# Softmax reciprocals in a hybrid decoder trunk: VectorE's reciprocal in place of ScalarE's logarithm and exponential

## What was changed

The pieces `pl` of ScalarE are gone. VectorE waits for its own add and makes the reciprocal of the same `dsum` buffer in place, within the piece `pd`. The signal `den` still comes from the add, so the next tile's denominators may start ahead of the reciprocal, and the multiply waits for the reciprocal's signal.

```diff
-    s_rec = signal("rec", [(g, t, f) for g, t in pieces("pl") for f in ("ln", "exp")])
+    s_rec = signal("rec", pieces("pd"))
...
-                elif kind == "pl":
-                    d = dsum[pieces("pl").index((g, i)) % 2]
-                    e.wait_ge(s_den.sem, s_den.at[g, i])
-                    e.activation(out=d[:], in_=d[:], func=AF.Ln).then_inc(s_rec.sem, 1)
-                    e.wait_ge(s_rec.sem, s_rec.at[g, i, "ln"])
-                    e.activation(out=d[:], in_=d[:], func=AF.Exp, scale=-1.0).then_inc(s_rec.sem, 1)
...
                                     op=ALU.add).then_inc(s_den.sem, 1)
+                    e.wait_ge(s_den.sem, s_den.at[g, i])
+                    e.reciprocal(out=dsum[n % 2][:], in_=dsum[n % 2][:]).then_inc(s_rec.sem, 1)
                 elif kind == "pn":
...
-                    e.wait_ge(s_rec.sem, s_rec.at[g, i, "exp"])
+                    e.wait_ge(s_rec.sem, s_rec.at[g, i])
```

## The computation

```python
def sink_attention(q, k, v, mask, sinks):
    s = jnp.einsum('...qhgd,...shd->...hgqs', q, k) * (HEAD_DIM ** -0.5)
    s = jnp.where(mask, s, NEG)
    sink = sinks.reshape(N_KV_HEADS, GROUP, 1, 1)
    m = jnp.maximum(jnp.max(s, axis=-1, keepdims=True), sink)
    e = jnp.exp(s - m)
    pr = e / (jnp.sum(e, axis=-1, keepdims=True) + jnp.exp(sink - m))
    return jnp.einsum('...hgqs,...shd->...qhgd', pr, v)

# the layer
proj = rmsnorm(x, g_pre_mix) @ w_in                 # q, k, v, u
attn = sink_attention(rope(q), rope(k), v, window_mask, sinks)
pooled = pool_mix(u)                                # trailing means, a linear map for each group
mix = concatenate([rmsnorm(attn), rmsnorm(pooled)]) @ w_out
x = x + rmsnorm(mix)
x = x + rmsnorm(square(relu(rmsnorm(x) @ w_up)) @ w_down)
x = x + sigmoid(x @ w_ple_gate + b) * (pe @ w_ple)
```

## Where the time went without the edit

| what | value |
| --- | --- |
| time, median of 3 runs | 908.22 us (906.96 to 908.60) |
| profiled execution: its slowest core | span 905.5 us, core 6 |
| spans of the 8 cores | 902.3 to 905.5 us |
| granted TensorE clock, mean by core | 0.949 to 0.957 |
| busy: TensorE, VectorE, ScalarE, GpSimd | 801.9, 441.9, 407.8, 388.6 us |
| chain that ended last: TensorE, VectorE, ScalarE | 75%, 8%, 5% |

### Its profile

One profiled execution on the slowest core, in us unless ns is written; L12 is line 12 of the kernel. 1 busy time (PEld: TensorE's weight loads), 2 busy tenths in 40 slices (PEclk: granted clock), 3 DMA queues, 4 the chain that ended last, 5 costly groups with the idle time before them and its releaser, 6 DMA issues.

```text
span 905.5 us, 17317 instructions; the slowest of 8 cores (902.3 to 905.5 us)
## 1 busy us (share of the span) xinstructions
PE 801.9 (89%) x5136; PEld 470.5 (52%) x5136; DVE 441.9 (49%) x908; ACT 407.8 (45%) x851; POOL 388.6 (43%) x452
## 2 busy tenths in 40 slices
PE   2655957799788999999899999899999899999987
PEld 0232522455345555655456555556665556668854
DVE  4773885589442053763454594335673324203214
ACT  3145344554544455245545245654444634324423
POOL 4044466246516656024685124654423732310434
PEclk9865976999989999999999999999999999999999
DMA  8999799899968678514586513486435575558983
GB/s 163 192 209 242 181 108 113 233 185 212 214 210 213 203 250 254 189 47 146 198 269 219 201 48 140 160 274 212 178 102 186 163 249 205 208 189 286 304 245 118
DMA packets 28201, 174.69 MB, mean 193 GB/s; under 512 B 4496, under 2 KB 5776, under 8 KB 10128
## 3 DMA queue, kind: packets, MB, share of 16 engines
q1 hardware_dynamic: 20944, 138.58, 45.4%
q0 software_dynamic: 6880, 34.93, 23.5%
q10 hardware_dynamic: 288, 0.08, 0.1%
HBM read 174.95 MB, written 32.90 MB: 230 GB/s over the span
## 4 chain that ended last, share of the span: by engine, by line
PE 75%; DVE 8%; issue 5%; ACT 5%; POOL 4%; DMA 2%; DVEq 0%; ACTq 0%; SPq 0%; POOLq 0%
PE ps L856 26%; PE ps L841 24%; PE ps L821 6%; PE ps L867 5%; PE ps L663 3%; PE ps L632 3%; PE ps L733 2%; PE ps L677 2%; POOL accP L622 2%; DMA xH<-xin 2%; DVE rt L1240 1%; PE ps L877 1%; DMA ring<-scr_dn 1%; PE ps L760 1%; DVE mixb L1328 1%
## 5 line engine op out<-in xcount | busy, mean ns | idle before, releaser
L856 PE MATMUL ps<-h1T,ring 128*128 128x384 bf16 (+1 forms) x1536 | 247.1, 319 | 1.7 <-DMA ring<-scr_dn 1.7
L841 PE MATMUL ps<-rot,ring 128*128 128x384 bf16 (+1 forms) x1440 | 223.0, 316 | 0.8 <-ACT hr L1042 0.7
L856 PEld LDWEIGHTS ps<-h1T,ring 128*128 128x128 bf16 x1536 | 148.5, 98 | 96.9 <-issue 16.2
L841 PEld LDWEIGHTS ps<-rot,ring 128*128 128x128 bf16 x1440 | 140.6, 98 | 81.8 <-issue 2.6
L1348 DVE TENSOR_TENSOR h1T<-hr 128x384 bf16<-128x384 bf16 (+1 forms) x192 | 84.3, 451 | 161.8 <-ACT hr L1042 161.3
L1042 ACT ACTIVATE hr<-ps 128x384 bf16<-128x384 f32 (+1 forms) x192 | 89.9, 473 | 110.3 <-PE ps L841 80.5
L622 POOL TENSOR_TENSOR accP<-accP,sq 128x384 f32<-128x384 f32 (+1 forms) x102 | 100.1, 981 | 65.7 <-ACT sq L895 53.5
L622 POOL TENSOR_TENSOR accB<-accB,sq 128x384 f32<-128x384 f32 (+1 forms) x42 | 41.1, 980 | 189.0 <-ACT sq L895 187.9
L867 PE MATMUL ps<-rot,ring 128*128 128x384 bf16 (+1 forms) x384 | 69.0, 321 | 4.2 <-DVE th L1359 1.9
L1441 POOL TENSOR_TENSOR xbuf<-xbuf,mixb 128x384 f32<-128x384 f32 (+1 forms) x48 | 46.7, 1004 | 50.4 <-DVE mixb L1328 50.4
L1359 DVE SCALAR_TENSOR_TENSOR th<-th,ps 128x384 f32<-128x384 f32 (+1 forms) x48 | 25.5, 532 | 73.3 <-ACT th L1072 73.2
(11 more groups left out here) (183 smaller groups left out, 982.6 us busy)
## 6 DMA issues: line engine op xcount, KB each, us to landing
ring<-scr_dn SPq DMA_DIRECT2D x43, 1024.0 KB, 5.7
ring<-scr_up SPq DMA_DIRECT2D x40, 1024.0 KB, 5.7
ring<-scr_gate SPq DMA_DIRECT2D x10, 1024.0 KB, 5.6
ring<-scr_out SPq DMA_DIRECT2D x9, 1024.0 KB, 5.8
y<-ff POOLq DMA_DIRECT2D x20, 384.0 KB, 5.3
xbuf<-xin SPq DMA_DIRECT2D x4, 1536.0 KB, 10.2
ring<-w_up POOLq DMA_DIRECT2D x5, 1024.0 KB, 12.4
scr_up<-ring SPq DMA_DIRECT2D x5, 1024.0 KB, 13.6
```

The source lines that it names most:

```text
L841: last = e.matmul(ps[:, mlp_bank((kind, g, i)), 0:M], lhsT=buf[:, k * 512 + (i % 4) * 128:k * 512 + (i % 4) * 128 + 128], rhs=rot_of(g, M) ...
L856: last = e.matmul(ps[:, bank, 0:M], lhsT=buf[:, k * 128:(k + 1) * 128], rhs=h1T[:, k, 0:M], start=(k == 0), stop=(k == 31))
```

## Measured

New time over old: 1.0351, so slower.

| | before | after |
| --- | --- | --- |
| time, median | 907.59 us | 938.38 us |
| span of the profiled execution, slowest core | 905.5 us | 936.4 us |
| busy: TensorE, VectorE, ScalarE | 801.9, 441.9, 407.8 us | 809.5, 495.5, 388.3 us |

The kernel became slower: the ratio is 1.0351, 95% interval 1.0331 to 1.037, about 31 us. The forecast was 932 us, between 917 and 950.

A forecast was written before the change was run, and what follows sets the result against it. The prediction took TensorE, 89% busy with 75% of the chain, as the limit. Added waits of 21.6 us in the first three groups and 2.2 us in the fourth and fifth made 24 us: 932 us, between 917 and 950.

The forecast's parts named there:

- the direction: Whole kernel: slower, given a chance of 0.87, against 0.07 for faster and 0.06 for within 0.2%.
- the mechanism: In attention, VectorE's reciprocal of the next tile delays the multiply on which in-order TensorE's numerators wait; 3.6 us each.
- the sum: Whole kernel: TensorE's added waits, 21.6 us in groups one to three and 2.2 us in four and five, 24 us.
- The price of the reciprocal: VectorE, 128x512, between adds and multiplies: assumed five add passes, 3.5 us, with one and eight passes as bounds.
- The waits of the first three groups: Attention, token groups one to three: two of three tiles' multiplies delayed 3.6 us, 7.2 us per group, 21.6 us.
- The fourth and fifth groups: Attention, where the multiply stands ahead of the next add: multiply 1.1 us late in each group, 2.2 us together.
- The strongest way to the other side: One-pass reciprocal, delays of 0.7 us each, ScalarE's freed 21.4 us releasing TensorE sooner: 905 us; faster had 0.07.

## Looking back

### Why the direction and the mechanism held, and the sum came out low

**The main cause.** The reciprocal holds VectorE's queue for 3.352 us per tile. In the first three groups of tiles the reciprocal of the next tile stands ahead of the multiply that empties the PSUM bank on which TensorE's next numerators (the matmuls of the exponentials with the values) wait. TensorE's waits for that multiply grew from 9.8 to 35.1 us, its own matmuls took 7.6 us more, and the kernel went from 907.59 to 938.38 us. With the reciprocal issued behind the multiply of the tile before, and nothing else altered, the loss was about 14.5 us (ratio 1.016). With an unread reciprocal added to the kernel before, whose logarithm and exponential stayed on ScalarE, it was about 26 us (1.029). With a one-pass add of 0.69 us in the reciprocal's place it was about 4.5 us (1.005). So both the length and the place in the queue are shown to matter, and most of the cost is there whether or not the multiply needs the result.

**The price of the reciprocal held.** The prediction assumed 3.5 us, five times the add, between bounds of one and eight adds; 3.352 us, 4.84 adds, was measured. Nothing in the traces before had pointed to five, so that the guess came this near is luck.

**The waits of the first three groups held.** The prediction read from the order add, add, multiply that two of three multiplies come 3.6 us late, 21.6 us for the three groups. The delay from add to multiply grew by 3.46 us in the second group, from 0.60 to 4.06, and the waits of TensorE for the multiply in these groups grew by 22.2 us, from 9.8 to 32.0. One part was not foreseen: in the first group the reciprocal of tile 0 also held back the second add by 1.9 us, as the two adds of the sinks had lain only 2.19 us apart.

**The step that failed: the sum ended at the waits.** The predicted loss was a sum of TensorE's waits, 24 us; the measured one is about 31 us, 30 to 34 by the ratio's interval. The waits for the multiply, 25.3 us, were near that. What the sum put at nothing is that TensorE's clock fell during such a wait and its matmuls behind it were slower: in the second group it was busy for 0.04 of 5.00 us, had 0.54 of its clock in the next 5 us, and eight matmuls of the MLP took 2.74 us that had taken 1.47. Its busy time rose by 7.6 us for the same matmuls. Waits, slower matmuls and 2.4 us less waiting for evictions make 30.5 of the 30.9 us between the profiled spans. All eight cores show the slower matmuls in the profiled executions: TensorE was busy for 798.0 to 801.9 us before and 805.3 to 811.3 after, and its mean granted clock was 0.949 to 0.957 before and 0.933 to 0.939 after. With the reciprocal in the last three groups alone it was busy for 801.1 to 807.2 us. Which waits bring the clock down stays open: with the reciprocal issued behind the multiply, a wait of 2.75 us in the second group was followed by a clock of 1.00 from 162 to 167 us, and with the one-pass add a wait of 2.42 us there was followed by a clock of 0.50 from 161 to 164 us.

**The fourth and fifth groups: the size and the place were off.** The prediction gave each a multiply 1.1 us late. In the fourth there was one wait of 0.97 us, and none of it lasted: the first add of the fourth group came 27.2 us later than in the kernel before, and so did that of the fifth. In the fifth group four instructions that scale catT, the attention's output, stood between the reciprocal and the multiply of the second tile; TensorE waited 2.1 us for that multiply and had 0.66 of its clock in the 5 us behind it. That group lost 3.8 us.

**The strongest way to the other side did not come.** It was a reciprocal of one pass, and ScalarE's freed 21.4 us paying back, for 905 us. With the one-pass add the kernel was still 0.5% slower than before. ScalarE's busy time fell from 407.8 to 388.3 us, and TensorE's waits for its evictions by 2.4 us.

The Trainium skill, "ScalarE: Activation LUTs" ("What it computes"), advises VectorE's reciprocal in place of ScalarE's own Reciprocal function. That is advice on accuracy; here VectorE's 3.352 us stood against two ScalarE instructions of 0.63 us each, so a logarithm and an exponential were the cheaper way on the traces.

### What to carry to other kernels

Before work is moved to an engine with idle time, list what stands behind it in that engine's queue, and ask which engine waits for that: 51% idle was no room here, since the moved instruction stood ahead of a multiply that held TensorE. If a long instruction must go there, issue it behind the short one that releases someone else. And add to a forecast of TensorE's waits that the matmuls behind a wait can run at half the clock, as they did here behind 5.02 us.

### What the runs showed of the hardware

- VectorE's reciprocal of 128x512 took 3.352 us, and 3.343 us with a bf16 output and a broadcast source, about 6.5 ns per column; an add of the same shape took 0.692 us.
- After a wait of 5.02 us TensorE's granted clock was 0.54 over the next 5 us, while it was busy for 4.69 of them; in the kernel before, where the wait at the same place was 1.61 us, it was 1.00 over the 4 us from 154 to 158. During the longer wait it was 1.00 at first and 0.50 in the last 2 us.
